# Two of a block's four weight sums by accumulating DMA, and the gated product of a block placed later in each engine's program

### Which function is being tuned?

```python
def _swiglu(h, w_gate, w_up, w_down):          # w_gate, w_up: 1024 x 2816
    g = h @ w_gate.astype(h.dtype)
    u = h @ w_up.astype(h.dtype)
    return (jax.nn.silu(g) * u) @ w_down.astype(h.dtype)

for layer in range(DEPTH):                     # DEPTH = 2
    ...
    h = _rmsnorm(x, norm_ffn_g[layer])
    x = x + _swiglu(h, ffn_w_gate[layer], ffn_w_up[layer], ffn_w_down[layer])
```

### Which lines change?

T1 and T3 are no longer summed by VectorE. After the loads of the block's quarters have landed, a DMA issued on GpSimd's queue reads the second quarter again from HBM and adds it into the RAW buffer (`accum_op=ALU.add`). T2 and T4 stay on VectorE, T2 now after the split of W11 and T4 after that of W22; before, T4 and the next block's T1, T3 and T2 followed the split of W21 together. The three loads of a block change their order from g, u, e to u, e, g. The silu, product, rounding and low part of block i-1 are each placed one product (the silu also one tap) later.

```diff
@@ Order.split / Order.sums
         self.add("split", u)
-        if idx[2] == W21:
+        if idx[2] == W11:
+            self.add("sum", *idx[:2], T2)
+        elif idx[2] == W22:
             self.add("sum", *idx[:2], T4)
-            if (idx[1] + 1) % FH:
-                self.sums(idx[0], idx[1] + 1, W11)
+        elif idx[2] == W21 and (idx[1] + 1) % FH:
+            self.sums(idx[0], idx[1] + 1, W11)
 
     def sums(self, layer, i, j):
         if j == W11:
-            for t in (T1, T3, T2):
-                self.add("sum", layer, i, t)
+            self.add("sum_in", layer, i, T1)
+            self.add("sum_in", layer, i, T3)
@@ ffn_order
                 product(T1)
-                late("silu_f")
                 tap("d")
                 ahead(T2)
                 product(T2)
-                late("mul_f")
+                late("silu_f")
                 tap("b")
                 ahead(W21)
                 product(W21)
-                late("high_f")
+                late("mul_f")
                 ahead(T3)
                 product(T3)
-                late("low_f")
+                late("high_f")
                 tap("c")
                 ahead(W22)
                 product(W22)
+                late("low_f")
@@ the loads of a block
-                for m, name, last in (("g", "wg", T4), ("u", "wu", W22), ("e", None, T4)):
+                for m, name, last in (("u", "wu", W22), ("e", None, T4), ("g", "wg", T4)):
@@ pool_program and the sums
+                elif kind == "sum_in":
+                    pool_sum(e, *a)
...
+        def pool_sum(e, l, i, which):
+            m = ("u" if which == T1 else "e", l, i)
+            src = I["wg"][l, i][:, 0:4] if which == T1 else I["wu"][l, i][:, 4:8]
+            e.wait_ge(*d_raw[raw_of[m]](*m))
+            e.dma_start(weights(l, i, which).rearrange("p (a b) -> p a b", a=4), src, accum_op=ALU.add).then_inc(
+                *d_sum[which, i % 2].did(l, i))
+
         def dve_sum(e, l, i, which):
             u, dst = o.first_unit[l, i], weights(l, i, which)
-            other = weights(l, i, {T1: W11, T3: W22, T2: T3, T4: T2}[which])
-            if which in (T1, T3):
-                for m in ("g", "u") if which == T1 else ("u", "e"):
-                    e.wait_ge(*d_raw[raw_of[m, l, i]](m, l, i))
-            elif which == T2:
-                e.wait_ge(*wsum(l, i, T3))
+            if which == T2:
+                e.wait_ge(*d_sum[T3, i % 2](l, i))
             else:
                 e.wait_ge(*wsum(l, i, T2))
                 e.wait_ge(*wlo("u", u + W21))
-            e.tensor_tensor(dst, dst, other, ALU.add).then_inc(*wsum.did(l, i, which))
+            e.tensor_tensor(dst, dst, weights(l, i, T3 if which == T2 else T2), ALU.add).then_inc(*wsum.did(l, i, which))
@@ act_split
-                e.wait_ge(*wsum(*idx))
+                e.wait_ge(*(d_sum[idx[2], idx[1] % 2](*idx[:2]) if idx[2] in (T1, T3) else wsum(*idx)))
```

More of the change, by code:

```diff
@@ L1268, in program @@
         sa, pool, acc, xnl, back = (signal(n) for n in ("sa", "pool", "acc", "xnl", "back"))
+        d_sum = {(t, z): signal(f"d_sum{t}{z}", 16) for t in (T1, T3) for z in range(2)}
         wsum, differ, comb, kept = (signal(n) for n in ("wsum", "differ", "comb", "kept"))
```

### Where does the old version spend its time?

The page is one execution under the profiler, slowest core; times in us unless marked ns, Lnnn a source line. Parts: engine busy times, 40 slices in busy tenths (PEclk is TensorE's granted clock), DMA queues, the critical chain, the costliest instruction groups (busy, mean ns, idle before and its releaser), DMA issues.

```text
span 2206.1 us, 29780 instructions
## 1 busy us (share of the span) xinstructions
PE 2082.4 (94%) x11721; PEld 1586.6 (72%) x11721; DVE 1286.7 (58%) x2134; ACT 899.2 (41%) x1496; POOL 151.5 (7%) x156
## 2 busy tenths in 40 slices
PE   9996899889999977899889999999999999999998
PEld 7876888888877757888888877777788644444433
DVE  7888875786666677866775765655554411222123
ACT  7765542454455535543553445633332200011012
POOL 0130000001000020000001001043200100000000
PEclk9998999999999998999999999999999999999999
DMA  5232333333321122333332522233226799999996
GB/s 210 76 104 73 130 131 109 125 135 105 99 79 59 42 67 88 142 117 107 141 115 77 180 64 75 75 74 79 72 86 228 298 427 426 427 427 426 426 427 261
DMA packets 102506, 375.49 MB, mean 170 GB/s; under 512 B 10976, under 2 KB 25568, under 8 KB 78816
## 3 DMA queue, kind: packets, MB, share of 16 engines
q1 hardware_dynamic: 97392, 365.55, 44.7%
q0 software_dynamic: 2192, 2.63, 0.9%
q10 hardware_dynamic: 2784, 5.41, 0.7%
HBM read 370.13 MB, written 2.10 MB: 169 GB/s over the span
## 4 chain that ended last, share of the span: by engine, by line
PE 65%; DVE 17%; DMA 8%; issue 4%; ACT 4%; SPq 1%; ACTq 0%; POOL 0%; DVEq 0%; POOLq 0%
PE PS L2493 11%; PE PS L2495 11%; PE PS L2494 11%; PE PS L2931 8%; DVE WL L1900 5%; PE PS L2973 4%; DMA RAW<-in_wg_dram 4%; DMA SL<-in_wgu_dram 4%; DVE RAW L1521 3%; PE PS L2565 2%; PE PS L2527 2%; PE PS L2529 2%; PE PS L2528 2%; ACT WH L1550 1%; PE PS L2641 1%
## 5 line engine op out<-in xcount | busy, mean ns | idle before, releaser
L1900 DVE TENSOR_TENSOR WL<-RAW,WH 128x512 fp32r<-128x512 f32 (+4 forms) x522 | 444.2, 855 | 246.6 <-ACT WH L1550 245.9
L1550 ACT ACTIVATE WH<-RAW 128x512 fp32r<-128x512 f32 (+4 forms) x522 | 384.7, 741 | 266.9 <-PE PS L2495 152.4
L2527 PE MATMUL PS<-HH,WH 128*128 128x256 f32 x704 | 207.4, 295 | 84.0 <-ACT S L1603 57.3
L2493 PE MATMUL PS<-HH,WH 128*128 128x512 f32 x688 | 278.4, 405 | 1.7 <-DVE ACC L2194 0.7
L2495 PE MATMUL PS<-HH,WL 128*128 128x512 f32 x688 | 268.8, 391 | 0.0
L2494 PE MATMUL PS<-HL,WH 128*128 128x512 f32 x688 | 268.1, 390 | 0.0
L2931 PE MATMUL PS<-SL,XS 128*64 128x512 f32 x928 | 220.8, 595 | 5.8 <-DMA SL<-in_wgu_dram 5.3
L2527 PEld LDWEIGHTS PS<-HH,WH 128*128 128x128 f32 x704 | 138.9, 197 | 94.0 <-DVE WL L1900 77.6
L2529 PE MATMUL PS<-HH,WL 128*128 128x256 f32 x704 | 203.9, 290 | 0.0
L2528 PE MATMUL PS<-HL,WH 128*128 128x256 f32 x704 | 203.8, 289 | 0.0
L2931 PEld LDWEIGHTS PS<-SL,XS 128*64 128x64 f32 x928 | 70.2, 137 | 134.5 <-issue 132.4
(11 more groups left out here) (409 smaller groups left out, 3668.9 us busy)
## 6 DMA issues: line engine op xcount, KB each, us to landing
SL<-in_wgu_dram SPq DMA_DIRECT2D x115, 1024.0 KB, 22.0
SL<-in_wdn_dram SPq DMA_DIRECT2D x52, 1024.0 KB, 24.4
RAW<-in_w_dram SPq DMA_DIRECT2D x46, 512.0 KB, 3.6
RAW<-in_wg_dram SPq DMA_DIRECT2D x44, 512.0 KB, 3.6
RAW<-in_wu_dram SPq DMA_DIRECT2D x44, 512.0 KB, 4.5
RAW<-in_wd_dram SPq DMA_DIRECT2D x32, 384.0 KB, 3.1
RAW<-in_wqkv_dram SPq DMA_DIRECT2D x24, 512.0 KB, 3.6
RAW<-in_wu_dram SPq DMA_DIRECT2D x44, 256.0 KB, 4.7
```

The costliest lines, as they stand in the source:

```text
L1550: e.activation(split_slot(WH, u)[:, 0:n], unscaled(u), ACT.Copy).then_inc(*whs.did("u", u))
L1900: e.tensor_tensor(wl, unscaled(u), wh.bitcast(F), ALU.subtract).then_inc(*wlo.did("u", u))
L2493: e.matmul(out, wh[:, w], xh, start=k == 0, stop=False)
L2527: e.matmul(out, wh[:, w], xh, start=opens and k == 0, stop=False, skip_group_check=True)
```

### How long did it take before?

| what | value |
|---|---|
| time, median of 3 (lowest, highest) | 2205.39 us (2201.79, 2208.02) |
| profiled execution, its time / its span | 2207.96 us / 2206.1 us |
| TensorE busy | 2082.4 us (94%) |
| VectorE busy | 1286.7 us (58%) |
| ScalarE busy | 899.2 us (41%) |
| GpSimd busy | 151.5 us (7%) |
| DMA, mean over the span | 170 GB/s |
| granted TensorE clock, mean | 0.982 |
| load of half of wu for a block: 256 KB, issue to landing | 4.7 us |
| 200 to 320 us (blocks of the feed-forward): TensorE busy, VectorE busy, DMA share | 106.44 us, 96.28 us, 0.37 |

### What did the forecast say?

TensorE was taken to bound the 44 gate and up blocks, with one hole per block. Of its 57.3 us of tap waits about 50 us would go: 2205 - 50 = 2155 us, range 2136 to 2182 us.

### Faster or slower?

Run time went down by 3.4%.

The changed kernel took 2131.2 us (median of 4, 2130.9 to 2134.1) against 2206.7 us of the kernel before in the same comparison (2201.8 to 2210.5): a ratio of 0.9662, 95% interval 0.964 to 0.9684, or 75.5 us less.

The account below looks back on a forecast made before the run.

Parts of the forecast that it names:

- the direction: Whole kernel: faster by over 0.3%, with a chance of 0.85; predicted 2155 us.
- TensorE sets the pace: Gate and up blocks: VectorE fills at most about 10.2 of 11.5 us, so TensorE's 10.3 us per block decides.
- the hole: TensorE's stand of 1.20 us per block before the W21 product, waiting for the tap of T1's result.
- cuts the hole twice: Tap no longer behind the silu; VectorE loses two sums of four, some 1.3 us per block, others spread out.
- the booked wait of 57.3 us: TensorE's tap wait in 36 blocks; all of it gone would give 2148 us, about 50 us was expected.
- The term at nothing: TensorE's own work in a block, taken as 10.3 us, with no gain counted from it.
- some waits would come back at the splits of T2 and T3: Blocks start with later sums, so waits reappear there; hence about 50 us expected of the 57.3 us.
- The feared way out: Accumulating DMAs take 5 us or more, T3 lands late, blocks grow 1 us: 2249 us; slower had chance 0.11.

### Why the prediction failed in size and held in direction

**The main cause of the measured 75.5 us is that the T1 and T3 sums, 1.2 us of VectorE's work per block and with them its wait for the block's loads, left the stretch of VectorE's program that set when TensorE got its tap.** Put back there one at a time in the changed kernel (2131.2 us), two idle adds of the sums' size gave 2168.9 us and a wait for the loads alone 2192.8 us; with both back, that is with the sums on VectorE in the new order and no accumulating DMA, the time was 2214.4 us. In the kernel before, the wait was the smaller part: VectorE's sums waited 11.2 us for loads in 16 of the 44 blocks, while the wait that was put back came to 55.1 us. The order of the silu and the taps was worth 8 us: moved alone it gave 2196.5 us, and taken back in the changed kernel 2139.3 us. The order of the three loads changed too and was not tried by itself.

**Right: the direction, and that TensorE sets the pace once the hole is gone.** The prediction held that a block would come down from 11.51 us to TensorE's own work. It did: TensorE is busy throughout a steady block of 10.02 us.

**Right in part: that the change cuts the hole twice, by the tap's place and by two sums less on VectorE.** The prediction gave neither a size. The tap's place alone moved the hole to the next tap, where TensorE waited 50.7 us instead of 57.3, because the silu and the tap behind it still waited for a VectorE with all four sums ahead. Spreading the sums alone gave 2205.2 us and no gain; spread and with the late steps moved, 2214.4 us. Taking operations or waits out of the stretch helped. The prediction also left out that VectorE, in order, waits for loads whose buffers it frees itself.

**Wrong, the step that missed the range: that TensorE's own work would stay at 11.51 - 1.20 = 10.3 us per block, so that the booked wait of 57.3 us was all there was to win.** The prediction expected 50 us of that wait to go, and 52.4 us of it went (57.3 to 4.9), so this term was about right. The term at nothing was TensorE's busy time: for the same 11721 matmuls it fell from 2082.4 to 2062.5 us, 19.9 of the 73.8 us between the two profiled spans. Two things in the traces make it up. A hole costs more than its booking: the same 84 matmuls are booked with 10.3 us around a hole and need 10.02 without one, so a steady block gave 1.49 us and not 1.20. With 36 tap waits that is about 10 us, an estimate. And nine blocks of before ran in part at the lower of TensorE's two clocks (1.2 instead of 2.4 GHz), with a granted clock of 0.79 to 0.87 and 11.8 to 12.9 us of TensorE's time instead of 10.3: about 14 us, an estimate too. They began behind the tap waits of 2.0 to 3.2 us; in the changed kernel no tap wait of that length and no such block is left in these stretches. The two estimates add up to more than 19.9 us, as the changed kernel's blocks need 10.1 us on average and not 10.02; no run took the two apart.

**Wrong in part: that some waits would come back at the splits of T2 and T3.** TensorE's tap waits in the changed kernel are 4.9 us over all blocks. What did come back is at T4 and hidden: ScalarE stands 0.8 us per block for T4's sum, and TensorE does not wait for the tap behind it.

**The feared way out, in which the added DMAs land late and a block grows to give 2249 us, did not come.** The DMA sums landed 5.6 us (T1) and 4.6 us (T3) after their issue (medians), about the 5 us or more that were feared. They fit: VectorE waited for T3's only 5.4 us in 6 places, as GpSimd stands for the loads in its place and the DMAs have most of a block of 10 us. With VectorE made to wait for the loads, a block took 11.8 us: 6.5 us from the load's issue until VectorE went on, 5.25 us more until the buffers were free for the next.

**What the DMAs themselves were needed for.** With all four sums on VectorE but T1's behind T4's low part and T3's and T2's behind that of W11, the kernel took 2146.6 us. So about 60 of the 75 us are to be had by order alone, once the order is right, and the changed kernel is 15 us faster than that. Two idle adds at like places in the changed kernel cost 27 us, so the price of VectorE's work depends on what stands around it. That VectorE's order with its hand-overs from ScalarE closes a ring of 10.8 to 10.9 us in these two kernels is read from their timelines and was not isolated.

### What carries over to other kernels?

When one engine's program holds a burst that another waits on, moving the waiter can just move the hole, as here from one tap to the next; follow the ring (TensorE, tap, split, low part, sums, silu, tap) and take work or waits out of the part that lies on it. An engine that is busy 9.9 of 11.5 us is not free: in an in-order program with hand-overs an added operation can cost its full length (two adds of 1.2 us together made a block 1.20 us longer). Look for waits on such a ring for a load whose buffer the engine frees itself later in the same program; put back alone, such a wait cost 62 us. And size a hole by comparing start to start with an undisturbed stretch (1.49 us against 1.20 booked here), and look at the granted clock behind the long ones.

### What did the runs show of the hardware?

The accumulating DMAs took more of the DMA engines per byte than the plain loads: q0 grew by 23.07 MB and 6.9% of the engines' span (from 0.9% of 2206 us to 7.8% of 2132 us), 0.30% per MB, against 0.13% per MB for the plain loads of q1 (365.55 MB, 47.2%). Their packets are also smaller, 1.8 KB on average against 3.8 KB on q1, and no run tells the adding from the packet size. The DMA share of a block doubled from 0.37 to 0.75. Of the plain loads beside them the 512 KB load of wg went from 3.6 to 5.8 us from issue to landing, while the 512 KB load of wu went from 4.5 to 4.2 us and the 256 KB load of wu from 4.7 to 3.3; all three stand at another place in the order as well. Over the kernel q1 took 44.7% of 2206 us before and 47.2% of 2132 us after for the same 365.55 MB, 2% more time. The Trainium skill says on the page "DMA: Bandwidth & Descriptors", section "Issuing engines are not separate DMA queues", that transfers issued by any engine end up on the same 16 DMA engines and interleave; the small loss on q1 agrees with that. Each issue kept GpSimd for 0.86 us, where SyncE's issues took 0.33 to 0.43 us.

TensorE's granted clock fell only behind the longer of its tap waits in these blocks: nine tap waits of 2.0 to 3.2 us had a stretch at the lower clock behind them, and no other did (they were of 0.9 to 2.1 us, one of them as long as some of the nine). Seven of the nine blocks took TensorE 11.8 us where the same work takes 10.3 at the full clock.
